# Page table kept on chip, log-forget pages gathered once in the set-up

### What does this kernel compute?

```python
def gather_pages(pool, page_table):
    rows = pool[page_table]                    # (8, 16, 128, ...)
...
# layer 1: a decay from the sum of log f between key and query
logf = jax.nn.log_sigmoid(h @ fox_w_f + fox_b_f)
cum = lax.cumsum(concat(gather_pages(cache_logf, page_table), logf))   # cache_logf (160, 128, 16) f32
p = softmax(where(visible, q @ k.T * scale + cum[query] - cum[key], -inf))
o = p @ v
...
x = x + o @ w_o[i];  x = x + conv_ffn(rms_norm(x))
```

### What does the change do?

The page table is loaded once, in the set-up, into a constant tile, and a second time as one column with a page number on each of 128 partitions. GpSimd gathers the 128 log-forget pages by one indirect transfer, one page on each partition, and the SP queue writes them to a scratch tensor in DRAM in the order of the table. Layer 1 then loads them from there in 16 pieces of eight pages, each behind four units of key pages. The gathered tile lies in space that a smaller GpSimd scratch area (2,048 bytes) leaves free. The wait for the table ahead of each attention's page loads is gone.

```diff
+        pages = const("pages", [1, NB * NPAGE], I32)
+        page_column = const("page_column", [P, 1], I32)
...
+        logf_dram = nc.dram_tensor("logf_scratch", [NB * NPAGE, PAGE, NH], F32, kind="Internal").ap()
...
 # set-up
+            logf_pages = at("logf_pages", [P, PAGE * NH], SPARE)
                 @block.sync
+                    table = page_table.rearrange("b n -> (b n)")
+                    sp.dma_start(page_column[:, :], table.rearrange("(p a) -> p a", a=1)).then_inc(s_table, 16)
+                    sp.dma_start(pages[:, :], row(table)).then_inc(s_table, 16)
                     sp.dma_start(xs_row[:, :], x_sample[:, 0, :]).then_inc(loaded, 16)
...
                     w.load(sp, 0)
+                    sp.wait_ge(s_gathered, 16)
+                    sp.dma_start(logf_dram.rearrange("q t h -> q (t h)"), logf_pages[:, :]).then_inc(s_kept, 16)
                 @block.gpsimd
...
+                    pool.wait_ge(s_table, 32)
+                    nc.gpsimd.indirect_dma_start(logf_pages[:, :], None, cache_logf.rearrange("q t h -> q (t h)"),
+                                                 bass.IndirectOffsetOnAxis(page_column[:, 0:1], 0)).then_inc(s_gathered, 16)
                     w.low(pool, 0)
...
 # attention, SP queue
-                    sp.dma_start(pages[:, :], row(page_table.rearrange("b n -> (b n)"))).then_inc(s_table, 16)
-                    sp.wait_ge(s_table, 16)
                     for u in range(UNITS):
...
                             sp.dma_start(kpage[u % K_SLOTS][:, j, :],
                                          cache_k[l, bass.ds(pid, 1)].rearrange("a t g d -> t (a g d)")).then_inc(s_kp[u % K_SLOTS], 16)
-                            if fox:
-                                sp.dma_start(logf[:, u // SEQ_UNITS, 2 * (u % SEQ_UNITS) + j, :],
-                                             cache_logf[bass.ds(pid, 1)].rearrange("a t h -> t (a h)")).then_inc(s_lf, 16)
+                        if fox and u % LF_UNITS == LF_UNITS - 1:
+                            b, n = u // SEQ_UNITS, 2 * (u % SEQ_UNITS + 1 - LF_UNITS)
+                            sp.dma_start(logf[:, b, n:n + 2 * LF_UNITS, :],
+                                         logf_dram[b * NPAGE + n:b * NPAGE + n + 2 * LF_UNITS].rearrange("q t h -> t q h"))\
+                                .then_inc(s_lf, 16)
...
 # attention, VectorE
-                            dve.wait_ge(s_lf, 16 * NB * NPAGE)
+                            dve.wait_ge(s_lf, 16 * UNITS // LF_UNITS)
...
-    nc = _bacc.Bacc("TRN2", target_bir_lowering=False, num_devices=1)
+    nc = _bacc.Bacc("TRN2", target_bir_lowering=False, num_devices=1, dynamic_dma_scratch_size=2048)
```

More of the change, by code:

```diff
@@ L25 @@
 RMS_EPS = 1e-6
+POOL_SCRATCH_FREED = 14 * 1024
 EXP_LN_SET = "natural_log_exp_and_others"
@@ L96, in trunk_program @@
         eps = const("eps", [P, 1])
+        pages = const("pages", [1, NB * NPAGE], I32)
+        page_column = const("page_column", [P, 1], I32)
+        SPARE = pos[0]
+        assert SPARE + POOL_SCRATCH_FREED <= start + room and NB * NPAGE == P
         xT = at("xT", [P, KT, TOK], X)
@@ L124, in trunk_program @@
         ncum_dram = nc.dram_tensor("ncum_scratch", [NH, SEQ], F32, kind="Internal").ap()
+        logf_dram = nc.dram_tensor("logf_scratch", [NB * NPAGE, PAGE, NH], F32, kind="Internal").ap()
+        s_gathered = ctx.enter_context(nc.semaphore("setup_logf_gathered"))
         mine, before = [], []
@@ L256, in setup @@
             s_t, s_e, s_g = sem("setup_transposed"), sem("setup_evacuated"), sem("setup_gain")
+            s_table, s_kept = sem("setup_page_table"), sem("setup_logf_kept")
+            logf_pages = at("logf_pages", [P, PAGE * NH], SPARE)
             spare = [R2 + (2 + j) * TILE for j in range(5)]
@@ L322, in _ @@
                         x.dve_sum(dve, k)
-            return x, dict(acc=((s_e, KT - 1), (s_e, KT)), scratch=(s_e, KT))
+            return x, dict(acc=((s_e, KT - 1), (s_e, KT)), scratch=(s_e, KT), kept=(s_kept, 16))
         def split_product(out, hi, lo, cols, parts, kt, before_tile=None):
@@ L474, in _ @@
                         sp.dma_start(outs[1], tokv[0:n, i, :]).then_inc(s_vout, 16)
+                    if "kept" in earlier:
+                        sp.wait_ge(*earlier["kept"])
                     sp.wait_ge(s_in, 64)
@@ L1143, in trunk_program @@
         SEQ_UNITS, SEQ_QUADS = NPAGE // 2, NPAGE // 4
+        LF_UNITS = 4
         ROWS = 4
@@ L1187, in attention @@
             score_rows = at(f"score_rows_{l}", [P, 2 * P], R2 + 2 * TILE + PAIR_COLS * 4 + 4 * P * 4)
-            pages = tile("pages", [1, NB * NPAGE], I32)
             stat = tile("stat", [P, 4, 4])
@@ L1220, in attention @@
             s_pv, s_right, s_o = sem(f"at_values_{l}"), sem(f"at_o_right_{l}"), sem(f"at_o_stored_{l}")
-            s_table, s_kp, s_vp = sem(f"dc_table_{l}"), [sem(f"dc_keys{j}_{l}") for j in range(K_SLOTS)], \
+            s_later, s_kp, s_vp = sem(f"dc_later_{l}"), [sem(f"dc_keys{j}_{l}") for j in range(K_SLOTS)], \
                 [sem(f"dc_values{j}_{l}") for j in range(V_SLOTS)]
@@ L1317, in _ @@
                                          cache_k[l, bass.ds(pid, 1)].rearrange("a t g d -> t (a g d)")).then_inc(s_kp[u % K_SLOTS], 16)
-                            if fox:
-                                sp.dma_start(logf[:, u // SEQ_UNITS, 2 * (u % SEQ_UNITS) + j, :],
-                                             cache_logf[bass.ds(pid, 1)].rearrange("a t h -> t (a h)")).then_inc(s_lf, 16)
+                        if fox and u % LF_UNITS == LF_UNITS - 1:
[3 more added lines that the diff above has]
+                                .then_inc(s_lf, 16)
                     if fox:
                         sp.wait_ge(s_new, 1)
-                        sp.dma_start(later[0:1, :, NPAGE - 1, :], logf_sample.rearrange("b a h -> a b h")).then_inc(s_table, 16)
+                        sp.dma_start(later[0:1, :, NPAGE - 1, :], logf_sample.rearrange("b a h -> a b h")).then_inc(s_later, 16)
                     sp.wait_ge(s_cp, 4)
@@ L1586, in sums_of_later_pages @@
                         if fox:
-                            dve.wait_ge(s_lf, 16 * NB * NPAGE)
-                            dve.wait_ge(s_table, 32)
+                            dve.wait_ge(s_lf, 16 * UNITS // LF_UNITS)
+                            dve.wait_ge(s_later, 16)
                         else:
```

### What does the profiler show before the change?

How to read it: one execution, slowest core, us unless ns; L and a number is a source line. 1 busy time by engine, 2 the same in 40 slices (tenths; PEclk the granted TensorE clock), 3 DMA queues, 4 the chain that set the end, 5 groups by cost and what they waited for, 6 DMA issues and landing times. The chain is left out here.

```text
span 2920.0 us, 49557 instructions
## 1 busy us (share of the span) xinstructions
PE 2718.0 (93%) x18928; PEld 2533.8 (87%) x18928; DVE 1406.8 (48%) x2062; ACT 929.9 (32%) x1403; POOL 999.6 (34%) x579
## 2 busy tenths in 40 slices
PE   6979978889999999999999788788899999999998
PEld 6976656689999999999999666566899999999998
DVE  5147777844344333333541655776444433333335
ACT  3028766632111211211310555444321121121112
POOL 2116656731232232232221454565212233222221
PEclk8989989999999999999999899999899999999999
DMA  2113303411111111111111333243201111111111
GB/s 106 58 42 99 90 19 115 118 59 44 44 43 58 43 43 56 45 44 58 35 50 41 99 98 102 59 124 116 73 30 45 57 43 43 58 43 48 52 44 66
DMA packets 177699, 183.20 MB, mean 63 GB/s; under 512 B 31943, under 2 KB 167585, under 8 KB 177478
## 3 DMA queue, kind: packets, MB, share of 16 engines
q1 hardware_dynamic: 175230, 172.67, 19.2%
q10 hardware_dynamic: 2304, 8.39, 0.8%
HBM read 172.19 MB, written 8.99 MB: 62 GB/s over the span
## 5 line engine op out<-in xcount | busy, mean ns | idle before, releaser
L335 PE MATMUL psum<-x_hi,w_hi 128*128 128x344 f32 x2688 | 576.4, 323 | 4.2 <-issue 2.7
L335 PE MATMUL psum<-x_lo,w_hi 128*128 128x344 f32 x2688 | 570.7, 320 | 0.0
L335 PE MATMUL psum<-x_hi,w_lo 128*128 128x344 f32 x2688 | 568.2, 320 | 0.0
L335 PEld LDWEIGHTS psum<-x_hi,w_hi 128*128 128x128 f32 x2688 | 450.1, 188 | 6.6 <-issue 3.8
L335 PEld LDWEIGHTS psum<-x_lo,w_hi 128*128 128x128 f32 x2688 | 454.9, 189 | 0.0
L335 PEld LDWEIGHTS psum<-x_hi,w_lo 128*128 128x128 f32 x2688 | 448.8, 188 | 0.0
L715 POOL TENSOR_TENSOR w_lo<-raw,w_hi 128x2048 fp32r<-128x2048 f32 x44 | 203.4, 4624 | 420.9 <-ACT w_hi L711 420.9
L905 POOL TENSOR_TENSOR act_lo<-gate,act_hi 128x1032 fp32r<-128x1032 f32 x44 | 106.3, 2416 | 702.4 <-ACT act_hi L863 702.4
L918 DVE TENSOR_TENSOR xT<-psum,xT 128x1032 f32<-128x1032 f32 x168 | 207.0, 1232 | 260.4 <-PE psum L335 256.1
L1848 POOL TENSOR_SCALAR rows<-rows,stat 128x128 f32<-128x128 f32 (+7 forms) x128 | 219.8, 1725 | 236.1 <-DVE stat L1555 235.5
L926 DVE TENSOR_TENSOR a_pad<-psum,rstd 128x1032 f32<-128x1032 f32 x44 | 54.3, 1233 | 385.5 <-PE psum L335 385.5
(11 more groups left out here) (226 smaller groups left out, 4203.6 us busy)
## 6 DMA issues: line engine op xcount, KB each, us to landing
kpage<-in_cache_k_dram SPq DMA_DIRECT2D x256, 128.0 KB, 2.1
vpage<-in_cache_v_dram SPq DMA_DIRECT2D x256, 128.0 KB, 2.0
raw<-in_ffn_w_a_dram SPq DMA_DIRECT2D x22, 1024.0 KB, 5.2
raw<-in_ffn_w_b_dram SPq DMA_DIRECT2D x22, 1024.0 KB, 5.1
raw<-in_ffn_w_down_dram SPq DMA_DIRECT2D x22, 1024.0 KB, 4.9
raw<-in_w_qkv_dram SPq DMA_DIRECT2D x10, 1024.0 KB, 5.0
ncum<-ncum_scratch ACTq DMA_DIRECT2D x16, 512.0 KB, 4.0
raw<-in_w_o_dram SPq DMA_DIRECT2D x6, 1024.0 KB, 5.0
```

The source lines that it names most:

```text
L335: last = nc.tensor.matmul(out[:, c, 0:NG], w[:, k, cols], r(k)[:, c * NG:(c + 1) * NG], start=(k == 0 and part == 0), stop=(k == kt - 1 an ...
```

### What were the times without the change?

| what | value |
| --- | --- |
| median of 3 runs | 2921.56 us (2917.26 to 2923.16) |
| span of the profiled execution | 2920.0 us |
| TensorE (PE) busy | 2718.0 us, 93% |
| DVE, ACT, POOL busy | 1406.8, 929.9, 999.6 us |
| PE busy from 1600 to 1700 us, 1700 to 1800 us (layer 1, key pages) | 79.42, 86.25 us; clock granted 0.89, 0.92 |
| PE busy from 450 to 730 us (layer 0, after its key pages) | 251.42 us of 280; clock granted 0.97 |
| DMA share from 1600 to 1700 us, 1700 to 1800 us | 0.34, 0.38 |

### What did the forecast say?

The prediction took the SP queue's issue rate to pace the forgetting layer's key part. It summed 2921.6 - 14 (key pages) + 2 (set-up) = 2909.6 us and predicted 2909 us, between 2898 and 2918 us.

### Faster or slower?

New time over old: 0.9889, so faster.

The changed kernel takes 2888.27 us, median of 4 runs (2886.39 to 2889.69), beside 2922.36 us for the kernel before on the same chip. The ratio is 0.9889 with a 95% interval of 0.9875 to 0.9903: 34 us faster, where 2909 us (2898 to 2918) was predicted. The direction was right, the size far too small.

What follows compares the result with a forecast made beforehand.

Steps and rivals of the forecast that it cites:

- the issue rate of the SP queue: Forgetting layer's attention: the queue's 128 key issues, 1.73 us each over 219.3 us, were said to pace the key part.
- the waits for pages would go: Forgetting layer's attention: TensorE's 25.7 us in 24 waits for key pages would be freed, though not all gained.
- the queue would then wait for slots: Forgetting layer's key pages: at 149 us against TensorE's 204 us, the SP queue would wait for free slots.
- figure of 1.10 us a page: SP queue, forgetting layer: a key page without its log-forget issue would cost 1.63 - 0.53 = 1.10 us.
- sum of 149 us: SP queue, forgetting layer: 141 us for 128 key pages plus about 8 us for 16 piece loads.
- about 170 us of TensorE work: Forgetting layer's key pages: the TensorE work assumed within the 204 us in which it turns pages.
- 88 to 90% busy: TensorE's expected busy share while turning key pages after the change, giving 189 to 193 us instead of 204.
- The term of 14 us: Forgetting layer's key pages: the gain taken, from a range of 11 to 15 us.
- The 90%: TensorE's busy share in the stick-breaking layer's stretch without pages, cited for the forgetting layer's expected share.
- their loop would fill the gap with other waits: Forgetting layer: DVE, ACT and GpSimd, looping with TensorE, would replace part of its 25.7 us of page waits.
- The set-up: Before the layers: two table loads and a 1 MB gather beside x would cost 1 to 3 us, taken as 2.
- the waits for the table ahead of each attention: Start of each attention: dropping the table loads would save nothing, the first page being used 18 us after issue.

### Why the direction was right and the size wrong

**The main cause.** In layer 1 of the kernel before, the SP queue made two issues for each of 128 pages, the key load and the log-forget load. With the read of the page number they cost 1.63 us a page, and the 128 key issues took 219.3 us. TensorE, which turns the pages, had to follow: 204.2 us from the first page to the last, with 25.7 us of waits for pages. Loading the log-forget values in 16 pieces brings a page down to 1.11 us. The pages are then turned within 168.0 us, 36.2 less, and the kernel takes 2888.27 us instead of 2922.36. With 128 loads of only 4 bytes put back between the key pages, they were turned within 208.8 us and the gain was gone (ratio 1.0033 to the kernel before). With the 16 pieces alone put into the kernel before, and nothing else of the change, the whole gain was there (168.3 us, ratio 0.9888). So the number of issues was the cause, and not the bytes or their form.

**What held.** The prediction said that the issue rate of the SP queue paced the key part, that the waits for pages would go, and that the queue would then wait for slots. All three show in the traces. Its figure of 1.10 us a page was right (1.11), and so was its sum of 149 us for the queue's own time: the queue spent 172.3 us on the 128 key pages, 24.0 of them in waits for slots, which leaves 148.3.

**The step that failed: how fast TensorE could go.** The prediction took about 170 us of TensorE work and let it run at 88 to 90% busy, so 189 to 193 us instead of 204. In the changed kernel TensorE is busy 166.79 of the stretch's 170.80 us, 98%. The term of 14 us should have been 36. The busy share makes most of this: 170 us at 98% is 174, a gain of 30. The 90% came from the stick-breaking layer's stretch without pages, where the other engines have other work to do. In layer 1's key stretch they were busy 114 (VectorE), 122 (ScalarE) and 109 us (GpSimd) of 207, so none could hold TensorE to 190 us by its work alone. It was only argued that their loop would fill the gap with other waits, and it did not: what TensorE still waited for GpSimd's rows in the changed kernel is 2.4 us in 6 waits.

The waits of TensorE in that stretch could have told this. The kernel before, from 1632 to 1839 us (us in total, times, longest us):

```profile
PE psum L1390 <- DMA kpage<-in_cache_k_dram: 25.7, 24, 2.9
PE psum L1364 <- POOL rows L1848: 1.1, 3, 0.5
PE psum L1390 <- DVE wt L1564: 0.2, 1, 0.2
```

And the changed kernel:

```profile
PE psum L1383 <- POOL rows L1867: 2.4, 6, 0.5
PE psum L1383 <- ACT kt L1793: 0.6, 2, 0.4
```

Of 28.0 us idle in the stretch before, 25.7 ended with a key page and 1.3 with another engine. From 1600 to 1870 us TensorE waited 8.3 us for GpSimd's rows, but only these 1.1 us among the key pages. The idle time to be expected after the change was the 28.0 less the 25.7, some 2 us, and it was 4.0.

**The clock.** The other part is that the same 1579 matmuls took 178.96 us before and 166.79 after. The granted clock was 0.94 of full speed in the stretch before and 1.00 after: before, TensorE spent part of the stretch at the lower of its two levels (1.2 and 2.4 GHz). Looked at in pieces of 20 us, the kernel before fell to the lower level for a part of one piece after TensorE had waited in the piece ahead of it, and again later (length, busy us of PE; the clock is the third from the end):

```profile
1672.00:1692.00 20.00, 16.95 (x161) 13.35 (x159) 11.76 (x40) 13.16 (x32) 12.30 (x7) 1.00 0.39 105
1692.00:1712.00 20.00, 16.25 (x127) 12.91 (x128) 9.03 (x31) 9.57 (x24) 6.24 (x4) 0.83 0.43 112
...
1792.00:1812.00 20.00, 16.56 (x137) 12.33 (x136) 10.54 (x35) 12.26 (x28) 9.70 (x5) 0.91 0.38 109
1812.00:1839.00 27.00, 22.60 (x216) 18.02 (x215) 14.71 (x51) 16.25 (x39) 12.85 (x9) 1.00 0.37 95
```

The last two rows show that idle time did not always bring it down: behind a piece with 16.56 us busy of 20 the clock was 1.00.

In the changed kernel TensorE was busy 18.98 us or more of each 20 us from 1654 to 1774 us, and the clock was 1.00 throughout. The clock goes with the waits over the stretch in every kernel run: 25.7 us of waits for pages with 0.94, 26.2 us with 0.96, 31.2 us with 0.95, and 1.00 in all three kernels without them. The 4-byte loads brought both back together. No run changed the clock alone, so that the waits bring the clock down is an association over six kernels and not shown by itself. While the queue set the pace, the slower clock should have cost nothing of its own, since the last page was turned 2.6 us after its issue, hardly longer than a page takes to land (2.1 us, median); this is argued too. The low clock does hide how little TensorE needs: it was busy 178.96 us in the stretch, and 12 us of that went with the low clock.

That the prediction's 170 us of work lies near the 166.79 us measured is therefore luck. It fits the mean busy share of the two 100 us pieces from 1600 to 1800 us, 83%, times 204 us, and the first of these pieces begins 32 us ahead of the stretch, where TensorE is busy 19.05 us of the 32. So the estimate was 9 us below the busy time, it took no account of the 12 us, and the two nearly cancel. The queue's time is to be set against TensorE's work at full clock, 167 us, and not against its busy time.

The Trainium skill, "TensorE: Matmul & The Clock Gate", section "HAM oscillation — how this bites in real kernels", describes a kernel whose waits for transfers between short groups of matmuls bring the clock down again and again. The trace of the kernel before agrees in kind, at 0.94 instead of 1.00 over the stretch.

**One more issue is free or dear.** With 64 pieces instead of 16 the queue took 179.2 us (174.5 without its waits for slots), and the time did not change (ratio 0.9888 against 0.9889): the queue is 17.9 us ahead when TensorE turns the first page, so the last page is there in time. A price of 0.30 us for each issue, the gain divided by the 112 issues saved, would have made it 14.6 us slower.

**The set-up.** The prediction put 2 us on it. TensorE starts at 18.7 us instead of 15.4. A kernel with the 16 pieces but no gather and nothing new in the set-up (it reads the first 128 pages, whatever the table says) took 2882.71 us, against 2882.79 for one with the gather and 64 pieces: the term is too small for the measured times to show. Nor does one trace show it further on: TensorE turns the first key page of layer 1 at 1636.2, 1637.7 and 1632.8 us in the three kernels with the gather, and at 1633.8, 1635.6 and 1630.7 in the three without, so executions alone differ by 5 us there. The two profiled executions differ by 2920.0 - 2884.6 = 35.4 us: 2.4 us later to the first page, 36.2 less in the stretch, 1.6 less behind the last page. What makes the 1.6 us is open.

**The table.** The prediction gave nothing for the waits for the table ahead of each attention. With the table kept on chip as the only change the time stayed (ratio 1.0003, 0.9993 to 1.0013).

### What carries over to other kernels?

Count a queue's own time, issues and register reads together, for each round of a loop, and compare it with what the consumer needs at full clock; small loads slipped in between large ones cost a full issue each, whatever their size. To size the gain of removing a wait, take the idle time of the bounding engine in that very stretch and see which waits end it: those that remain set the new busy share, not the share of some other stretch. Once the queue's last load is there before its consumer wants it, further savings on the queue are worth nothing.

### What did the runs show of the hardware?

- A load of 4 bytes holds the SP queue as long as one of 8 KB: 0.32 against 0.33 us in the record. A page goes from 1.11 to 1.70 us with the load of 4 bytes, and to 1.63 us with that of 8 KB. The Trainium skill, "DMA: Bandwidth & Descriptors", section "Rules for kernel authors", says that transfers under 64 KB pay mostly overhead and should be merged; the traces agree for the 128 single loads, and here the overhead that counts is the queue's; but 64 pieces of 16 KB ran no slower than 16 of 64 KB. The same page, section "Issuing engines are not separate DMA queues", calls the time on the issuing sequencer usually small relative to the transfer. In the kernel before, 1.63 us a page stood against 2.1 us from issue to landing, and it was what bound the stretch.
- 16 loads of eight pages each hold the queue hardly longer than single-page loads do: 0.43 to 0.44 us in the record against 0.33, and about 0.5 us more from key page to key page: the last page before the first piece is issued at 1617.20 + 8.34 = 1625.54 us and the next at 1627.13, 1.59 us later, against 1.11.
- The two table loads and the 1 MB gather beside the loads of x moved TensorE's start from 15.4 and 16.1 us (two kernels with nothing new in the set-up) to between 18.6 and 18.8 us (three kernels), of which 0.7 us is the later issue. With one table load alone it started at 16.9 us. No run had the gather without the table loads.
